# Attention scores in a two-layer trunk: half-height matmuls in two groups, or full-height matmuls on zero-padded keys in one

## The edit

Queries and keys get tiles of their own. In `kT` every key head has a slot of 128 rows, its 64 rows filled and the other 64 zeroed once by GpSimd. The score matmul contracts over all 128 rows: the query block with two heads against the key slot, whose zero rows drop the other head. All heads of a step form one group. A bank of transposes is copied by one copy for each query block and two for each key block (20 copies of 256 columns per layer, 9 of them for the last three banks, in place of 7 of 512 columns). Some scratch tiles find new places.

```diff
+            pool.memset(kT[DH:P, :, :].rearrange("p (s two) t -> p s two t", two=2)[:, :, 0, :], 0.0).then_inc(s_zero, 1)
+            pool.memset(kT[0:DH, :, :].rearrange("p (s two) t -> p s two t", two=2)[:, :, 1, :], 0.0).then_inc(s_zero, 1)
...
-                if part == 0:
-                    if k == 0:
-                        pe.wait_ge(s_qkc, QKT_BANKS * (l + 1))
-                    if k >= 2:
-                        pe.wait_ge(s_sm, NSTEP * l + k - 1)
-                else:
-                    pe.wait_ge(s_half, halves_before(l, k) + 1)
-                for j, qb, qh, kb, kh in places:
-                    if qh == halves[part]:
-                        last = pe.matmul(bank[4 + k % 2][:, j * n:(j + 1) * n], qkT[qh * DH:(qh + 1) * DH, qb, t * P:(t + 1) * P],
-                                         qkT[kh * DH:(kh + 1) * DH, kb, 0:n], start=True, stop=True)
-                last.then_inc(s_sc if part == len(halves) - 1 else s_half, 1)
+                if k == 0:
+                    pe.wait_ge(s_qkc, QKT_COPIES * (l + 1))
+                    if l == 0:
+                        pe.wait_ge(s_zero, 2)
+                if k >= 2:
+                    pe.wait_ge(s_sm, NSTEP * l + k - 1)
+                for j, h in enumerate(heads):
+                    q, slot, _ = head_place(br, h)
+                    last = pe.matmul(bank[4 + k % 2][:, j * n:(j + 1) * n], qT[:, q, t * P:(t + 1) * P], kT[:, slot, 0:n],
+                                     start=True, stop=True)
+                last.then_inc(s_sc, 1)
...
                 if k == 0 and r < NSTEP:
-                    scores(l, r, 0)
-                if k == 1 and r < NSTEP:
-                    scores(l, r, 1)
+                    scores(l, r)
...
-                act.copy(qkT[:, 2 * b:2 * b + 2, :].rearrange("p k t -> p (k t)"), bank[4 + b % 4][:]).then_inc(s_qkc, 1)
+                for j in range(2):
+                    is_q, at = block_of(2 * b + j)
+                    src = bank[4 + b % 4][:, j * T:(j + 1) * T]
+                    if is_q:
+                        act.copy(qT[:, at, :], src).then_inc(s_qkc, 1)
+                    else:
+                        act.copy(kT[0:DH, at, :], src[0:DH, :]).then_inc(s_qkc, 1)
+                        act.copy(kT[DH:P, at + 1, :], src[DH:P, :]).then_inc(s_qkc, 1)
```

More of the change, by code:

```diff
@@ L75 @@
 QKT_BANKS = QKT_BLOCKS // 2
+Q_BLOCKS = sum(HEADS.values()) // 2
+K_BLOCKS = QKT_BLOCKS - Q_BLOCKS
 STEPS = [(b, 0, list(range(i, min(i + 4, HEADS[b])))) for b in "ABC" for i in range(0, HEADS[b], 4)]
@@ L91, in head_place, with block_of, copies_before @@
     if b == "A":
-        return h % 3, h // 3, 3, h // 3, V_AT[b] + (h // 3) * DH
-    first = 4 if b == "B" else 8
-    return first + h // 2, h % 2, first + HEADS[b] // 2 + h // 2, h % 2, V_AT[b] + h * DH
+        return h % 3, h // 3, V_AT[b] + (h // 3) * DH
+    first = {"B": 3, "C": 5}[b]
+    return first + h // 2, (2 if b == "B" else 6) + h, V_AT[b] + h * DH
+def block_of(n):
+    q, k = 0, 0
+    for b in "ABC":
+        for kind, count in ((True, HEADS[b] // 2), (False, KV[b] // 2)):
+            if n < count:
+                return (True, q + n) if kind else (False, 2 * (k + n))
+            n -= count
+            if kind:
+                q += count
+            else:
+                k += count
+def copies_before(b):
+    return sum(1 if block_of(n)[0] else 2 for n in range(2 * b))
+QKT_COPIES = copies_before(QKT_BANKS)
 def in_pieces(cg):
@@ L138, in bass_trunk @@
         val = sb("val", [P, TB, V_LEN])
-        qkT = sb("qkT", [P, QKT_BLOCKS, T])
+        qT = sb("qT", [P, Q_BLOCKS, T])
+        kT = sb("kT", [P, 2 * K_BLOCKS, T])
         qk = work[:, :].rearrange("p (t c) -> p t c", t=TB)
@@ L143, in bass_trunk @@
         probT = work[:, TB * D + 2 * COL:TB * D + 3 * COL]
-        score3 = sb("score3", [P, COL])
-        score = [work[:, TB * D:TB * D + COL], work[:, TB * D + COL:TB * D + 2 * COL], score3[:, :]]
+        score3 = gates[:, 0, 3 * D - COL:3 * D]
+        score = [work[:, TB * D:TB * D + COL], work[:, TB * D + COL:TB * D + 2 * COL], score3]
         logits_T = work[0:2 * N_EXP, TB * D:TB * D + T]
-        qkT_flat = qkT[:, :, :].rearrange("p k t -> p (k t)")
-        gain = qkT_flat[:, 0:D]
-        squares = qkT_flat[:, D:3 * D]
+        gain = qT[:, :, :].rearrange("p k t -> p (k t)")[:, 0:D]
+        squares = [qT[:, :, :].rearrange("p k t -> p (k t)")[:, D:2 * D], work[:, TB * D + COL:TB * D + 3 * COL]]
         rope_tmp = gates[:, 1, 3 * D - COL:3 * D]
@@ L160, in bass_trunk @@
         xg_lo = sb("xg_lo", [P, KT, P], F32R)
-        pick = sb("pick", [P, TB, P], F32R)
+        pick = aT_hi[:, 1, FG:2 * FG].rearrange("p (t c) -> p t c", t=TB)
         back_hi = sb("back_hi", [P, T], F32R)
@@ L195, in bass_trunk @@
         unread = sb("unread", [P, 1])
-        ssq = sb("ssq", [P, 2, TB])
-        ssum, var, std, rstd = (sb(n, [P, TB]) for n in ("ssum", "var", "std", "rstd"))
+        stats = sb("stats", [P, 6, TB])
+        ssq = stats[:, 0:2, :]
+        ssum, var, std, rstd = (stats[:, n, :] for n in range(2, 6))
         mx, nmx, den, sink_d, sink_e, rden = (sb(n, [P, 4, 4]) for n in ("mx", "nmx", "den", "sink_d", "sink_e", "rden"))
@@ L223, in bass_trunk @@
         s_sc = sem("s_sc")
-        s_half = sem("s_half")
+        s_zero = sem("s_zero")
         s_sm = sem("s_sm")
@@ L540, in qk_bank @@
                 if b >= 4:
-                    pe.wait_ge(s_qkc, QKT_BANKS * l + b - 3)
+                    pe.wait_ge(s_qkc, QKT_COPIES * l + copies_before(b - 3))
                 for j in range(2):
@@ L547, in qk_bank, with scores @@
                 last.then_inc(s_qkt, 1)
[L549 to L554, removed]
+            def scores(l, k):
                 br, t, heads = STEPS[k]
                 n = (t + 1) * P
[L559 to L562, removed]
-                if part == 0:
-                    if k == 0:
-                        pe.wait_ge(s_qkc, QKT_BANKS * (l + 1))
-                    if k >= 2:
-                        pe.wait_ge(s_sm, NSTEP * l + k - 1)
-                else:
-                    pe.wait_ge(s_half, halves_before(l, k) + 1)
-                for j, qb, qh, kb, kh in places:
-                    if qh == halves[part]:
-                        last = pe.matmul(bank[4 + k % 2][:, j * n:(j + 1) * n], qkT[qh * DH:(qh + 1) * DH, qb, t * P:(t + 1) * P],
-                                         qkT[kh * DH:(kh + 1) * DH, kb, 0:n], start=True, stop=True)
-                last.then_inc(s_sc if part == len(halves) - 1 else s_half, 1)
+                if k == 0:
[9 more added lines that the diff above has]
+                last.then_inc(s_sc, 1)
             def prob_transpose(l, k):
@@ L590, in weigh_values @@
                 for j, h in enumerate(heads):
-                    v = head_place(br, h)[4]
+                    v = head_place(br, h)[2]
                     for kb in range(t + 1):
@@ L863, in norm_squares @@
                 for t in range(TB):
-                    a = (2 * ch + t) * COL
-                    act.activation(squares[:, a:a + COL], xs[:, t, ch * COL:(ch + 1) * COL], ACT.Square,
+                    a = t * COL
+                    act.activation(squares[ch][:, a:a + COL], xs[:, t, ch * COL:(ch + 1) * COL], ACT.Square,
                                    accum_out=ssq[:, ch, t:t + 1]).then_inc(s_ssq, 1)
```

## The program it belongs to

```python
h = rms_norm(x, norm_mix[layer])
proj = jnp.einsum('btd,dc->btc', h, w_in[layer])
qa, ka, va, qb, kb, vb, qc, kc, vc, gate_logits = jnp.split(proj, SPLIT_POINTS, axis=-1)
# rope on q and k; A: 6 query heads on 2 key heads; B: 4 heads; C: 6 heads
# per head, at 256 tokens:  softmax(q @ k.T * 64**-0.5 + mask) @ v   (A adds a sink to the denominator)
merged = gates[:, :, 0] * y_a + gates[:, :, 1] * y_b + gates[:, :, 2] * y_c
x = x + jnp.einsum('btd,de->bte', merged, w_out[layer])
# then a dense SwiGLU (layer 0) or 8 experts, top 2 (layer 1); a final norm at the end
```

## Where the time went without the edit

| what | value |
|---|---|
| time, median of 3 (lowest to highest) | 1667.2 us (1666.98 to 1669.22) |
| span of the profiled execution | 1666.9 us |
| busy: PE, VectorE, ScalarE | 98%, 76%, 63% |
| share of TensorE in the chain that ended last | 96% |
| busy in 99 to 129 us: PE, VectorE, ScalarE | 30.0, 14.5, 18.4 us |
| score matmuls (L572) | 128 instructions, 0.27 to 0.48 us, median 0.376 |
| copies to `qkT` (L911), 512 columns | 14, median 0.608 us |
| another ScalarE copy from PSUM (L987), 256 columns | 123, mean 0.392 us |
| first scores waiting for the copies (L572 for L911) | 3.2 us, 2 times, longest 1.6 |

### One profiled run, no edit

How to read it: one execution, slowest core, us unless ns; L and a number is a source line. 1 busy time by engine, 2 the same in 40 slices (tenths; PEclk the granted TensorE clock), 3 DMA queues, 4 the chain that set the end, 5 groups by cost and what they waited for, 6 DMA issues and landing times.

```text
span 1666.9 us, 22632 instructions
## 1 busy us (share of the span) xinstructions
PE 1631.0 (98%) x7565; PEld 1333.2 (80%) x7565; DVE 1266.1 (76%) x1240; ACT 1054.3 (63%) x1076; POOL 33.7 (2%) x56
## 2 busy tenths in 40 slices
PE   7999999999999999999999999999999999999997
PEld 6877878887787787888888888888888888888885
DVE  5654664545664476888888888888888888888886
ACT  5455654344555555776776776776776776776775
POOL 0000000000000002400000000000000000000000
PEclk9999999999999998999999999999999999999999
DMA  9533545555453343999999999999999999999993
GB/s 342 188 131 98 164 165 190 189 190 188 153 173 130 101 160 124 333 366 354 350 365 345 350 365 344 350 365 343 349 366 343 350 365 344 350 366 343 341 366 143
DMA packets 331401, 455.99 MB, mean 274 GB/s; under 512 B 15152, under 2 KB 267312, under 8 KB 331360
## 3 DMA queue, kind: packets, MB, share of 16 engines
q1 hardware_dynamic: 330720, 453.14, 80.2%
q0 software_dynamic: 640, 2.30, 0.4%
HBM read 454.34 MB, written 1.05 MB: 273 GB/s over the span
## 4 chain that ended last, share of the span: by engine, by line
PE 96%; DVE 2%; ACT 1%; DMA 0%; issue 0%; DVEq 0%; SPq 0%
PE bank L482 30%; PE bank L484 29%; PE bank L483 29%; PE bank L572 2%; PE bank L693 2%; PE bank L594 1%; PE bank L780 1%; PE bank L779 1%; PE bank L582 1%; PE bank L512 1%; DVE work L1154 0%; DVE xs L1240 0%; PE bank L531 0%; DMA qkT<-in_norm_mix 0%; DVE t_lo L1160 0%
## 5 line engine op out<-in xcount | busy, mean ns | idle before, releaser
L1132 DVE TENSOR_TENSOR w_lo<-raw_ring,w_hi 128x2048 fp32r<-128x2048 f32 x429 | 982.4, 2292 | 266.9 <-ACT w_hi L851 258.3
L851 ACT CAST w_hi<-raw_ring 128x2048 fp32r<-128x2048 f32 x429 | 819.8, 1913 | 160.2 <-PE bank L484 158.7
L482 PE MATMUL bank<-w_hi,xg_hi 128*128 128x512 f32 x896 | 360.4, 402 | 0.0
L484 PE MATMUL bank<-w_hi,xg_lo 128*128 128x512 f32 x896 | 351.4, 392 | 0.0
L483 PE MATMUL bank<-w_lo,xg_hi 128*128 128x512 f32 x896 | 349.8, 390 | 0.0
L482 PE MATMUL bank<-w_hi,t_hi 128*128 128x512 f32 x656 | 265.5, 405 | 1.7 <-DVE gates L1236 1.4
L484 PE MATMUL bank<-w_hi,t_lo 128*128 128x512 f32 x656 | 257.5, 392 | 0.0
L483 PE MATMUL bank<-w_lo,t_hi 128*128 128x512 f32 x656 | 257.3, 392 | 0.0
L482 PE MATMUL bank<-w_hi,aT_hi 128*128 128x512 f32 x536 | 210.1, 392 | 2.3 <-DVE aT_lo L1298 2.3
L484 PE MATMUL bank<-w_hi,aT_lo 128*128 128x512 f32 x536 | 208.9, 390 | 0.0
L483 PE MATMUL bank<-w_lo,aT_hi 128*128 128x512 f32 x536 | 208.6, 389 | 0.0
(11 more groups left out here) (157 smaller groups left out, 1020.1 us busy)
## 6 DMA issues: line engine op xcount, KB each, us to landing
raw_ring<-in_w_moe_gate SPq DMA_DIRECT2D x224, 512.0 KB, 5.3
raw_ring<-in_w_moe_up SPq DMA_DIRECT2D x224, 512.0 KB, 6.5
raw_ring<-in_w_moe_down SPq DMA_DIRECT2D x224, 512.0 KB, 6.0
raw_ring<-in_w_in SPq DMA_DIRECT2D x88, 512.0 KB, 4.6
raw_ring<-in_w_ff_gate SPq DMA_DIRECT2D x22, 512.0 KB, 3.9
raw_ring<-in_w_ff_up SPq DMA_DIRECT2D x22, 512.0 KB, 4.9
raw_ring<-in_w_ff_down SPq DMA_DIRECT2D x22, 512.0 KB, 3.9
raw_ring<-in_w_br SPq DMA_DIRECT2D x16, 512.0 KB, 4.3
```

Of the source, the lines that this page charges most:

```text
L482: pe.matmul(to, l_hi, r_hi, start=first, stop=False)
L484: return pe.matmul(to, l_lo, r_hi, start=False, stop=last)
L851: act.copy(w_hi[:, u % SPLIT, :], raw_ring[:, u % RAW, :]).then_inc(s_hi, 1)
L1132: dve.tensor_tensor(w_lo[:, s, :], raw_ring[:, u % RAW, :], w_hi[:, s, :].bitcast(F32), ALU.subtract).then_inc(s_lo, 1)
```

## A guess before measuring

TensorE was taken to set the pace in both attention stages, so its savings come off the end: 1667.2 - 16.5 + 2.5 = 1653.2 us, stated as 1653.5 us, range 1650.5 to 1658.

## Measured

Faster: a run takes 0.62% less time than it did.

The changed kernel takes 1656.9 us (1656.67 to 1658.48, 4 runs) against 1667.2 us: ratio 0.9938 with a 95% interval of 0.9926 to 0.9951, so 10.3 us or 0.6% faster. The profiled execution has a span of 1656.6 us.

The account below looks back on a forecast made before the run.

Parts of the forecast that it names:

- The price of the edges: TensorE's score groups in attention: changing height costs 0.10 us ahead and 0.21 behind each of 46 groups, 14.3 us removed.
- returning to the rounded type: TensorE, behind each score group: the change back from fp32 costs 0.11 us, for 20 fewer groups 2.2 us removed.
- The matmuls themselves: Score matmuls on TensorE: unchanged, since contraction rows add no time, only columns and weight loads do.
- The strongest way to slower: Score matmuls: full height costs twice half height, adding 20 us, about 1673 us; chance of slower 0.02.
- The key copies: ScalarE, before each layer's first scores: nine copies take 2.8 us in place of 1.56, adding 2.5 us in all.

## Review

### Why the prediction was right

**The main cause.** The predicted 1653.5 us (range 1650.5 to 1658) against a measured 1656.9: the direction and the range hold, the gain was put at 13.7 us and is 10.3. The gain comes from the contraction height of the score matmuls. TensorE loses about 0.4 us whenever a group of 64-row matmuls stands between 128-row ones, at the two edges of the group, whether it holds two or four instructions of 128 or 256 columns. The kernel before had 46 such groups. With all score matmuls cut back to 64 rows and kept in one group per step, the kernel took 1665.3 us, which by the medians gives back 8.4 of the 10.3, and 4.4 to 7.5 us between executions with the same granted clock. With full-height matmuls in two groups per step, as before, it took 1659.3 us, and at the same clock the time of the changed kernel (1657.8 and 1658.5 against 1658.5); merging the groups is worth much only because each half-height group paid. The Trainium skill, in "TensorEngine Tiling (Array Packing)", section "Key Properties", says that a change of the tiling mode drains TensorE. The timelines agree in that both edges cost time: four half-height instructions took 0.97 us up to the start of the second matmul behind them, four full-height ones 0.68, and the start came 0.09 later. That the engine is drained there can't be seen in them.

**The price of the edges: right mechanism, too small, and split wrongly.** The prediction took 0.31 us per group for the height and another 0.11 for returning to the rounded type, 46 x 0.31 + 20 x 0.11 = 16.5 us. The return costs almost nothing: an added full-height group of two instructions cost 0.45 us from its start, of which 0.44 are the matmuls. The 0.11 belongs to the height as well, which makes it about 0.4 for each of the 46 groups, some 18 us (the first group of each layer follows idle time and pays only behind it). Against these 18.2 us stand the waits: 3.2 us more for the key copies and 3.3 us by which the value matmuls start later. That would shorten the attention stages by 11.7 us, and they became 10.7 us shorter. The last 1.0 us is not placed.

**The matmuls themselves: right.** Scores over 128 rows were taken to cost what they cost over 64. The median duration was 0.376 us and is 0.379. The distances between starts say the same: two more instructions in a group cost 0.22 us at 128 columns and 0.43 to 0.44 at 256, over 64 rows and over 128. The strongest way to slower that was named, full-height scores at twice the cost (about 1673 us), did not come. "TensorE: Matmul & The Clock Gate" in the Trainium skill says, in its table "Why this matters for your kernels", that one matmul over 32 rows takes the time of one over 128; the trace agrees for 64.

**The key copies: right mechanism, too small.** The nine copies ahead of the first scores were put at 2.8 us, 0.31 each. Full-height ones come every 0.26 us, but the six half-height ones every 0.39, with no overlap: 3.12 us. The 0.39 us taken for a lone copy of 256 columns was a mean over 112 such copies and 11 of 512 columns (median 0.373); that changes little here. The wait for the copies doubled from 3.2 to 6.4 us, where the prediction had 2.5 more. With seven full copies per layer in their place the kernel took 1650.6 us and this wait was 3.3 us; at the same granted clock (0.994) it took 1653.4 against 1656.7 to 1656.9.

**What was missed: the waits that stood just behind.** The prediction asked only what the longer copies delay, not whether the faster steps would run into ScalarE. By the weight loads' records the value matmuls waited 0.8 us for the copied probabilities before and 5.7 us after; their starts came 3.3 us later in all. It is the shorter steps that make them wait, not the copies: by the same records the wait was 1.6 us at half height with the same copies, and 6.1 us with the seven short copies at full height.

**Partly luck.** That the time fell inside the range owes something to errors that cancel. The edges were put 1.7 us too low (16.5 for 18.2). The key copies took 0.7 us more than forecast, the value matmuls' wait 3.3 us that were put at nothing, and about 1 us is open. Together these are 3.3 us of the 3.7 between the sum (1653.2 us) and the measured time; the other 0.4 us lies outside the attention stages, which save 10.7 us where the whole saves 10.3. Had the edges been worth only the 16.5 us, the same misses would have given 1658.6 us (1653.2 + 5.4), just outside the range.

### What to carry to other kernels

When small-contraction matmuls are scattered between full-height ones, price their edges and not their arithmetic: look at the distance from the last full-height start to the second one behind the group, and compare it with the same for a full-height group. Padding the contraction with zeros cost TensorE nothing here (0.22 us for two instructions of 128 columns at either height), but the padded layout moved work to the engine that fills it: nine copies in 3.12 us in place of three in 1.56. And once a stage of the pacing engine is shortened, look for the next engine on the loop. Letting the first scores start ahead of the last copies took 2.5 us per layer from the visible wait, but the time stayed at 1656.5 us: the wait had only moved. And before a difference of a few microseconds is put down to a change, compare executions with the same granted clock: 8.4 us between two medians were 4.4 to 7.5 us at the same clock.

### What the runs showed that was not expected

- ScalarE's copies of 64x256 that go in turn to rows 0 to 63 and 64 to 127 start 0.39 us apart, one after the other's whole length, while 128x256 copies of about the same length (median 0.39 us, against 0.37) start 0.26 us apart. Whether half height or the change of rows does this was not tried.
- TensorE's granted clock fell to half for some 3.5 us behind the idle time before the first scores of layer 1, in the kernel before (1.58 us idle) and in the changed one (3.14 us idle), but in neither in layer 0, whose idle times were as long (1.59 and 3.28 us). In the profiles of the half-height kernel and of the one with two full-height groups it fell in layer 0 as well (0.58 and 0.70 in 100 to 104 us, behind 3.25 us idle). At half clock the projection matmuls came every 0.43 us in place of 0.23. What decides it stays open, and it spreads the times: the runs of the half-height kernel took 1661.3 to 1661.6 us where the mean granted clock was 0.994 or 0.995, and 1665.0 to 1668.1 us where it was 0.990 or 0.992.
